# The low parts of 16 weight chunks, moved from VectorE to GpSimd

## The edit

GpSimd makes the low part of 16 chunks of the even layer's first product, in place of VectorE: every second of the first chunks after the gates' own (numbers 1, 3, 5 and 7) and then every third (10 to 43). It counts them with a semaphore of its own, "wp", and TensorE and the load ring wait on "wp" for those chunks. GpSimd now walks the same list of steps as the others, with a step "pa" for each set of additions. The semaphore "gfree" is folded into "gr0" (its third count).

```diff
--- before.py
+++ after.py
@@ -21,6 +21,7 @@
 SR = 5
 LOOK = 3
 NS = 6
+POOL = (1, 3, 5, 7, 10, 13, 16, 19, 22, 25, 28, 31, 34, 37, 40, 43)
 LANES = 3
 OPEN = 8
 
@@ -130,6 +131,7 @@
         self.back, self.turn, self.ahead = [], 0, 0
         self.mods = []
         self.early = []
+        self.low, self.onpool = [], set()
         self.stat, self.nb_free, self.roots = {}, None, {}
         self.end = {}
         self.ready = set()
@@ -269,7 +271,9 @@
 
     def chunk(self, src, m):
         j = len(self.chunks)
-        n = self.load(src, m, [("wh", j + 1), ("wl", j + 1)])
+        low = self.up("wp" if j in self.onpool else "wl")
+        self.low.append(low)
+        n = self.load(src, m, [("wh", j + 1), low])
         self.chunks.append((n, m))
         self.chunk_end.append(0)
         return j
@@ -356,7 +360,7 @@
         self.step("r4")
         self.nb_free = ("tw", 2)
         self.split_chunk(ck[0])
-        b, f = self.bank(("gfree", 1))
+        b, f = self.bank(("gr0", 3))
         for c, j in enumerate(cg):
             self.marks += 1
             self.chunk_end[j] = self.marks
@@ -562,6 +566,7 @@
         self.stat[name] = (self.at("sq"), self.at("pa"), self.at("on"), self.nb_free)
         self.up("sq", 10 if name == "s2" else 8)
         if pooled:
+            self.step("pa", a=int(name[1]))
             self.up("pa", 5)
         self.up("on", 6 if name == "s2" else 3 if pooled else 8)
 
@@ -661,6 +666,8 @@
         eq = Gemm("eq", 0, 0, WAB, 0, 8, 0, RAW, True, True, True)
         ek = Gemm("ek", 0, 0, WAB, 0, 8, 1024, RAW, True, False, True)
         eo = Gemm("eo", 0, 0, WAB, 0, 8, 3072, RAW, True, False, True)
+        first = len(self.chunks) + 4
+        self.onpool.update(first + i for i in POOL)
         self.call(self.even_start, eq, ek, eo, [weights(eq, 0), weights(eq, 4)], [gates(0), gates(1)],
                   [weights(ek, 0), weights(ek, 4)], [weights(eo, 0), weights(eo, 4)])
         for h in range(4):
@@ -880,10 +887,10 @@
     with ExitStack() as ctx:
         plan = Plan(w)
         seq, stat, end = plan.seq, plan.stat, plan.end
-        names = ("g wh wl zero fill sc mm mr mt mv md cb sf sq pa on sr am gm out sil1 hm1 hh1 hl1 xu1 sil2 hm2 hh2 hl2 xu2 "
+        names = ("g wh wl wp zero fill sc mm mr mt mv md cb sf sq pa on sr am gm out sil1 hm1 hh1 hl1 xu1 sil2 hm2 hh2 hl2 xu2 "
                  "nt nh nl xh xr rx "
                  "qe ke ve cge vce bge yh yl gte mce gae mae ma2 o2h o2l rse yc qs qr qi qn rm ro rd x3h x3l "
-                 "as am1 ae ap atp at agp oh ol two tw fin gr0 gmm gfree gab gq att cve cvs cvt cvq eve eoe "
+                 "as am1 ae ap atp at agp oh ol two tw fin gr0 gmm gab gq att cve cvs cvt cvq eve eoe "
                  "ezt eze sqe ske sve szt sze m1 m1p m1t m2 m2p m3 m3p m4 m4p md1 mhh m5 m5s m5p m6 zh zl "
                  "k1 k1p k1a k1l k1m k2 k2p k2e k3 k3p p0e p1e p1q p1r p1o xt pst pm ope opc ph pl oze ome rh rl dv")
         S = {n: ctx.enter_context(nc.semaphore(f"s_{n}")) for n in names.split()}
@@ -1086,7 +1093,8 @@
                 if gm.raw and kind in ("fa2", "fb2"):
                     xh, xl, b = RXH, RXL, T + 2
                 _, h, l = parts(s.chunk)
-                pe.wait_ge(S["wl"], s.chunk + 1)
+                name, v = plan.low[s.chunk]
+                pe.wait_ge(S[name], v)
                 order = [(j, k) for j in range(len(gm.tiles)) for k in range(s.nk)]
                 if gm.first and not (kind == "k" and s.k0):
                     order.sort(key=lambda o: o[1])
@@ -1338,17 +1347,23 @@
 
         @block.gpsimd
         def _(pool):
-            for name in ("s2", "s3", "s4", "s5"):
-                sq0, pa0, _, _ = stat[name]
-                n = WIDE[name]
-                for k in range(1, 6):
-                    pool.wait_ge(S["sq"], sq0 + k + 1)
-                    if k > 1:
-                        pool.wait_ge(S["pa"], pa0 + k - 1)
-                    pool.tensor_tensor(SQ[:, 0, 0:n], SQ[:, 0, 0:n], SQ[:, 1 + (k - 1) % 2, 0:n], ALU.add) \
-                        .then_inc(S["pa"], 1)
-                if name == "s4":
-                    pool.memset(G[:, 4:6, :], 0.0).then_inc(S["fill"], 1)
+            for s in seq:
+                if s.kind == "split" and s.chunk in plan.onpool:
+                    a, h, l = parts(s.chunk)
+                    pool.wait_ge(S["wh"], s.chunk + 1)
+                    pool.tensor_tensor(l, a, h.bitcast(F32), ALU.subtract).then_inc(S["wp"], 1)
+                elif s.kind == "pa":
+                    name = f"s{s.a}"
+                    sq0, pa0, _, _ = stat[name]
+                    n = WIDE[name]
+                    for k in range(1, 6):
+                        pool.wait_ge(S["sq"], sq0 + k + 1)
+                        if k > 1:
+                            pool.wait_ge(S["pa"], pa0 + k - 1)
+                        pool.tensor_tensor(SQ[:, 0, 0:n], SQ[:, 0, 0:n], SQ[:, 1 + (k - 1) % 2, 0:n], ALU.add) \
+                            .then_inc(S["pa"], 1)
+                    if name == "s4":
+                        pool.memset(G[:, 4:6, :], 0.0).then_inc(S["fill"], 1)
 
         @block.scalar
         def _(act):
@@ -1684,7 +1699,7 @@
                     act.activation(OH[:, s.a, :], ps[:, 0:T], ACT.Copy).then_inc(S["oh"], 1)
                 elif s.kind == "g1":
                     t2 = G[0:4, 2, 0:T]
-                    act.wait_ge(S["gfree"], 1)
+                    act.wait_ge(S["gr0"], 3)
                     act.activation(t2, G[0:4, 1, 0:T], ACT.Abs).then_inc(S["gab"], 1)
                     act.wait_ge(S["gab"], 1)
                     act.activation(t2, t2, ACT.Exp, scale=-1.0).then_inc(S["gab"], 1)
@@ -2017,7 +2032,7 @@
             dve.memset(SCP[:, :, :], 0.0).then_inc(S["zero"], 1)
             for s in seq:
                 ps = P[:, s.bank, :]
-                if s.kind == "split":
+                if s.kind == "split" and s.chunk not in plan.onpool:
                     a, h, l = parts(s.chunk)
                     dve.wait_ge(S["wh"], s.chunk + 1)
                     dve.tensor_tensor(l, a, h.bitcast(F32), ALU.subtract).then_inc(S["wl"], 1)
@@ -2243,10 +2258,10 @@
                 elif s.kind == "g1":
                     dve.wait_ge(S["gmm"], 1)
                     dve.tensor_scalar(G[0:4, 1, 0:T], ps[0:4, T:2 * T], V[0:4, VEC["bf"][0]:VEC["bf"][1]], None, ALU.add) \
-                        .then_inc(S["gfree"], 1)
+                        .then_inc(S["gr0"], 1)
                 elif s.kind == "g2":
                     ig, b, t2, top, neg = (G[0:4, i, 0:T] for i in range(5))
-                    dve.wait_ge(S["gfree"], 1)
+                    dve.wait_ge(S["gr0"], 3)
                     dve.tensor_scalar(top, b, 0.0, None, ALU.min).then_inc(S["dv"], 1)
                     own += 1
                     dve.wait_ge(S["dv"], own)
```

## What the kernel has to compute

```python
def even_layer(x, pre_g, post_g, w_in, conv_w, b_i, b_f, hn_g, w_out):
    h = rmsnorm(x, pre_g)
    u = h @ w_in
    qa, ka, va, oa, za, ia, fa, qb, kb, vb, zb = split_cols(u, EVEN_SPLITS)
    qk = silu(causal_dwconv(concatenate([qa, ka]), conv_w))
    ...
    ha = sigmoid(oa) * mlstm(qa, ka, va, ig, lf)      # 4 heads of 256
    ya = head_norm(ha, hn_g, A_HEADS) * silu(za)
    hb = stick_breaking(heads(qb), heads(kb), heads(vb))  # 8 heads of 128
    yb = hb * silu(zb)
    y = concatenate([ya, yb]) @ w_out
    return x + rmsnorm(y, post_g)
```

## Baseline

| | before |
|---|---|
| time, median of 3 runs | 1312.62 us (1310.84 to 1321.03) |
| span of the profiled execution | 1311.6 us |
| TensorE (PE) busy | 1290.6 us, 98% |
| VectorE (DVE) busy | 904.2 us, 69% |
| ScalarE (ACT) busy | 654.0 us, 50% |
| GpSimd (POOL) busy | 26.7 us, 2% |
| low parts on VectorE, 1,024 columns and smaller | 358, 429.3 us, mean 1219 ns |
| high parts on ScalarE | 358, 368.9 us, mean 1042 ns |
| 850 to 1110 us, the even layer | TensorE 255.5, VectorE 198.4, ScalarE 172.2, GpSimd 0.0 us busy of 260.0 |
| granted TensorE clock, mean | 0.998 |

### Its profile

The page is one execution under the profiler, slowest core; times in us unless marked ns, Lnnn a source line. Parts: engine busy times, 40 slices in busy tenths (PEclk is TensorE's granted clock), DMA queues, the critical chain, the costliest instruction groups (busy, mean ns, idle before and its releaser), DMA issues. The chain is left out here.

```text
span 1311.6 us, 23543 instructions
## 1 busy us (share of the span) xinstructions
PE 1290.6 (98%) x9338; PEld 1200.3 (92%) x9338; DVE 904.2 (69%) x1490; ACT 654.0 (50%) x1082; POOL 26.7 (2%) x25
## 2 busy tenths in 40 slices
PE   8999999999998999999999999999999999999998
PEld 6788888888898999999999999999999999999998
DVE  4768775556659486654885555698886656689873
ACT  4523221223237555554665444666666765556553
POOL 0000000000020000000100000200000000100000
PEclk9999999999999999999999999999999999999999
DMA  9855655556545354445646655655554454436750
GB/s 355 275 196 182 203 193 193 206 179 215 165 150 160 99 165 142 142 143 166 185 153 210 208 179 170 184 166 172 164 155 149 139 185 159 145 113 215 224 188 32
DMA packets 201627, 230.38 MB, mean 176 GB/s; under 512 B 7088, under 2 KB 191664, under 8 KB 201520
## 3 DMA queue, kind: packets, MB, share of 16 engines
q1 hardware_dynamic: 201232, 228.62, 54.6%
q10 hardware_dynamic: 288, 0.28, 0.1%
HBM read 227.82 MB, written 1.05 MB: 175 GB/s over the span
## 5 line engine op out<-in xcount | busy, mean ns | idle before, releaser
L1120 PE MATMUL P<-XHB,WH 128*128 128x256 f32 (+1 forms) x1696 | 516.7, 305 | 5.5 <-DVE WL L2023 3.0
L1121 PE MATMUL P<-XLB,WH 128*128 128x256 f32 (+1 forms) x1696 | 510.0, 301 | 0.0
L1122 PE MATMUL P<-XHB,WL 128*128 128x256 f32 (+1 forms) x1696 | 509.9, 301 | 0.0
L2023 DVE TENSOR_TENSOR WL<-W,WH 128x1024 fp32r<-128x1024 f32 x358 | 429.3, 1219 | 94.8 <-ACT WH L1572 94.6
L1572 ACT ACTIVATE WH<-W 128x1024 fp32r<-128x1024 f32 x358 | 368.9, 1042 | 233.9 <-PE P L1122 138.1
L1120 PEld LDWEIGHTS P<-XHB,WH 128*128 128x128 f32 x1696 | 318.9, 188 | 24.4 <-issue 5.6
L1121 PEld LDWEIGHTS P<-XLB,WH 128*128 128x128 f32 x1696 | 318.8, 188 | 14.2 <-issue 0.5
L1122 PEld LDWEIGHTS P<-XHB,WL 128*128 128x128 f32 x1696 | 319.2, 188 | 13.7
L1120 PE MATMUL P<-GH,WH 128*128 128x256 f32 (+1 forms) x372 | 121.2, 326 | 0.0
L1121 PE MATMUL P<-GL,WH 128*128 128x256 f32 (+1 forms) x372 | 120.6, 324 | 0.0
L1122 PE MATMUL P<-GH,WL 128*128 128x256 f32 (+1 forms) x372 | 120.6, 324 | 0.0
(11 more groups left out here) (330 smaller groups left out, 1888.1 us busy)
## 6 DMA issues: line engine op xcount, KB each, us to landing
W<-in_ffn_w_in SPq DMA_DIRECT2D x88, 512.0 KB, 4.8
W<-in_w_in_ab SPq DMA_DIRECT2D x72, 512.0 KB, 4.5
W<-in_w_modt SPq DMA_DIRECT2D x56, 512.0 KB, 3.9
W<-in_w_in SPq DMA_DIRECT2D x52, 512.0 KB, 4.3
W<-in_ffn_w_out SPq DMA_DIRECT2D x40, 512.0 KB, 4.8
W<-in_w_in_c SPq DMA_DIRECT2D x32, 512.0 KB, 4.7
W<-in_w_out_ab SPq DMA_DIRECT2D x16, 512.0 KB, 4.1
W<-in_w_out_c SPq DMA_DIRECT2D x16, 512.0 KB, 4.3
```

Of the source, the lines that this page charges most:

```text
L1120: pe.matmul(o, h[:, k, c], xh[:, kk, a:b], start=kk == 0, stop=False)
L1121: pe.matmul(o, h[:, k, c], xl[:, kk, a:b], start=False, stop=False)
L1122: mm = pe.matmul(o, l[:, k, c], xh[:, kk, a:b], start=False, stop=kk == gm.nk - 1)
L2023: dve.tensor_tensor(l, a, h.bitcast(F32), ALU.subtract).then_inc(S["wl"], 1)
```

## Forecast, written ahead of the run

The prediction took TensorE to bound the kernel. About 2 us gained at two waits, less 1.2 us for a late low part, gave a gain of about 1 us or less in 1,312.6: 1,311.6 us, range 1,307.5 to 1,316.

## Measured

Slower: a run takes 1.0% more time than it did.

The changed kernel took 1327.58 us (median of 4 runs, 1326.41 to 1335.3) beside 1313.86 us of the kernel before: ratio 1.0102, 95% interval 1.0074 to 1.013. The kernel got slower by about 1%. The forecast was 1311.6 us, in a range of 1307.5 to 1316. Each kernel is compared with runs of the kernel before in its own set, where that one took 1313.86, 1316.4 and 1321.78 us in the three sets.

The account below looks back on a forecast made before the run.

Parts of the forecast that it names:

- TensorE is the limit: Where the change acts, 820 to 1110 us, TensorE was said to bound the kernel, not VectorE.
- The ceiling that the prediction set: Relieving only VectorE can win no more than TensorE's waits for low parts between 820 and 1110 us, 2.5 us.
- VectorE doesn't keep the whole saving: On VectorE, a subtraction took 1.77 us, not 1.2, beside GpSimd's addition of squares, so part of about 20 us is lost.
- GpSimd's speed: GpSimd's subtraction of 1,024 columns was estimated at 2.8 to 4 us, from its additions of squares.
- one low part that GpSimd would finish too late: The low part started at 871.09 ends near 874.6 on GpSimd, about 1.2 us after TensorE wants it.
- The gain of about 2 us: TensorE's two waits near 881 and 894 us, about 1 us each, should shrink, giving back about 2 us.
- The way to the other side: GpSimd needs 6 us per low part, TensorE waits about 1 us at each of 16: about 1,328 us; slower by over 1%: 0.05.

Follow-up runs that it names:

- the emptied list: The changed kernel with an empty list of chunks for GpSimd, so every low part is on VectorE again: 1316.33 us, ratio to before 0.9998.

## Afterwards

### Why the prediction was wrong

**The main cause.** While GpSimd does a subtraction that reads SBUF, an instruction of VectorE with two inputs in SBUF that starts after it stands still until it has ended. A low part of 1.22 us took 3.14 us beside one, a subtraction of 0.42 us took 2.40, six steps of the convolution 5.0 and not 3.0. Over the 16 moved subtractions VectorE was held 27.5 us and saved 17.6, so it, the engine on which TensorE waits in this stage, became 9.9 us slower and not 20 us faster. The proof is in two kernels that keep every low part on VectorE: with a subtraction on GpSimd beside them, for which nobody waits, the kernel took 1329.0 us against 1316.4; with a fill of 2,048 columns in its place, which only writes, 1316.4. Both took out GpSimd's delay of a low part; they differ in the reading (and in length, 2.5 us each against 1.8). With the 16 moved subtractions replaced by fills the kernel took 1310.9 us.

The Trainium skill, page "SBUF — State Buffer", section "Who interferes with whom", states this rule: "A DVE instruction with two SBUF inputs contends with a GpSimd instruction that reads SBUF, not with one that only writes it", and the one that came second waits until the first has ended. The traces agree in each part: 3.14 us beside a reading GpSimd, 1.22 beside a writing one; where VectorE's low part began first, it kept its 1.21 us and GpSimd's subtraction took 3.57 us in place of 2.4; and a reciprocal with one input, 1.3 us of it beside GpSimd's subtraction, kept its 1.75 us.

**What bounds the kernel.** That TensorE is the limit was right. The ceiling that the prediction set, 2.5 us of waits for low parts, was too low: with fills in place of the moved subtractions the kernel gained 5.5 us, and TensorE's idle time between 850 and 980 us alone fell by 3.0. A loss has no such bound. VectorE was just in time for the low parts near 854, 881 and 903 us (waits of 0.3, 1.0 and 0.2 us), and these waits became 2.3, 2.9 and 1.6 us. The low part that had ended at 881.04 us ended at 886.86, 5.8 us later (1.6 of it from ahead of the stage), and TensorE's matmul behind it began 5.8 us later too.

**"VectorE doesn't keep the whole saving".** This is the step that failed. The prediction saw a subtraction of 1.77 us beside GpSimd's short additions of squares, 0.55 us above its 1.22, and took it as a small tax, for which its sum has no term: the hold stood at nothing. It measured 1.7 us for each moved subtraction. The 0.55 was the rest of a short addition, since VectorE waited to its end: the row began at 656.05 us, the additions ended at 656.73, and VectorE 1.1 us behind that. A subtraction of 1,024 columns is 2.7 us long, and 15 of the 16 had an instruction with two inputs waiting beside them. The length to carry over was GpSimd's own, not the excess of one row. The trace of before had a longer hold, 0.9 us over 1.22, beside additions of 512 columns:

```profile
377.48 3.54 POOL L1348 TENSOR_TENSOR SQ<-SQ 128x512 f32<-128x512 f32 x2 [10.33 <-ACT SQ L1376]
377.76 2.10 DVE L2023 TENSOR_TENSOR WL<-W,WH 128x1024 fp32r<-128x1024 f32 x1
```

For each moved subtraction the sum should have had 1.1 us saved and 1.7 lost, on the engine that TensorE waits for.

**GpSimd's speed.** 2.8 to 4 us were expected and 2.7 measured (2719 ns mean). The prediction also gave 1.2 us to one low part that GpSimd would finish too late. That did not come: TensorE has no wait released by GpSimd.

**The gain of about 2 us.** The prediction had two waits of 1 us, near 881 and 894 us, shrink by the relief. Near 894 that came true even in the changed kernel: no wait for a low part is left there. Near 881 the wait grew from 1.0 to 2.9 us. With nothing held both went, the waits for low parts fell from 2.5 to 0.3 us, and the kernel gained 5.5 us (1310.9 against 1316.4). So the mechanism was right and its term too small; 1 to 1.5 us of the 5.5 may be the pace of the matmuls and not the relief.

**The way to the other side.** The prediction's rival named 1,328 us, near the measured 1327.6. That is luck, as its mechanism did not occur: GpSimd at 6 us for each low part, unable to keep up. GpSimd took 2.7 us and sat idle 117 us before its 16 subtractions.

**What made it larger.** Behind two of the longer waits, of 2.9 and 2.3 us, the granted clock fell to its lower level, 1.2 GHz of 2.4, for some microseconds (means of 0.60 and 0.64 over 4 us), which cost about 3 us more; before the change it was 1.00 there. The Trainium skill, page "TensorE: Matmul & The Clock Gate", section "Part 1: The HAM clock gate (the "warmup" mystery)", has the clock fall to half when the engine has been idle; the traces agree in that each drop stands behind a wait, but not each such wait has one. A wait of 2.3 us near 858 us was followed by a clock of 1.00 in this profile and of 0.58 in the other one of the same kernel, and with only the 9 later low parts moved a wait of 2.3 us had no drop behind it. Idle time (5.7 us more between 850 and 980 us) and the clock make up the loss of that stretch. Between the norms at the two ends of the even layer the changed kernel took 7.7 us more than before in one profile, 10.2 in the other. That is 0.6 to 0.8% of the kernel, and the measured ratios, 1.0102 and 1.0055, lie around it.

What stays open: how much of the gap between the two ratios is the pace described below, and the split of the loss between the first 7 and the later 9 chunks. With the later 9 alone the ratio was 1.0016 (0.9983 to 1.0049). No kernel had GpSimd read a single input, so that its reading holds VectorE is shown for a subtraction with two inputs against a fill with none. That a longer kernel follows from VectorE's hold is shown; how much of it each wait passes on was measured in one or two profiles alone.

### What to carry to other kernels

Before work with a read of SBUF goes to GpSimd, list what VectorE does beside it: each instruction with two SBUF inputs can be held to GpSimd's end. A move surely relieves VectorE only if its saving is larger than GpSimd's own time, or if VectorE is idle or on one-input work then; here each saved 1.1 us and cost 1.7. An engine that idles a lot in sum may still be just in time in one stage; there a delay goes through whole, and a lengthened wait of TensorE can cost clock too. Test such a theory with a bystander: the same instruction, with nobody waiting for it, and a twin that only writes.

### What else the runs showed

Matmuls of 256 columns start at one of two paces in stretches without a wait: 443 or 444 in 50 us (0.113 us apart) or 427 (0.117 us), at a granted clock of 1.00 in either. The stretch of 1250 to 1300 us had the slower pace in one of two profiles of the changed kernel and in none of the six other kernels. That of 480 to 530 us had it in both profiles of the changed kernel (371 and 374 matmuls), with the emptied list (372) and in both kernels with fills (371), but not before (382), with the subtraction beside (382) or with the 9 later low parts moved (383); no edit acts there. One long stretch at the slower pace is worth 3 to 5 us, as much as many changes. What sets it was not found.
